# Decoder step with routed experts: GpSimd gathers the weights of every second 32-row unit

**Profile.** One profiled execution on the slowest core, in us unless ns is written; L12 is line 12 of the kernel. 1 busy time (PEld: TensorE's weight loads), 2 busy tenths in 40 slices (PEclk: granted clock), 3 DMA queues, 4 the chain that ended last, 5 costly groups with the idle time before them and its releaser, 6 DMA issues. The chain is left out here.

```text
span 2301.0 us, 45405 instructions
## 1 busy us (share of the span) xinstructions
PE 2086.9 (91%) x17456; PEld 1650.6 (72%) x17456; DVE 1393.3 (61%) x2625; ACT 1035.6 (45%) x1648; POOL 810.7 (35%) x932
## 2 busy tenths in 40 slices
PE   7999899899967799999999989999999999999950
PEld 7666667679956799998556567777777777777740
DVE  4678555422077545453575468787777777777616
ACT  3355434322144233332121056766676766676612
POOL 0112211000043000000144237667767666667644
PEclk9999999999978799999999999999999999999975
DMA  4000333311010455443124269999999999999984
GB/s 159 14 1 1 111 152 136 99 63 46 1 56 3 139 172 197 137 151 99 37 88 163 85 219 328 322 337 308 312 330 324 324 315 326 308 327 322 312 283 177
DMA packets 102270, 418.92 MB, mean 182 GB/s; under 512 B 25285, under 2 KB 35278, under 8 KB 72194
## 3 DMA queue, kind: packets, MB, share of 16 engines
q1 hardware_dynamic: 63362, 319.92, 38.4%
q0 software_dynamic: 38512, 96.46, 16.3%
q10 hardware_dynamic: 288, 1.05, 0.1%
HBM read 371.04 MB, written 59.96 MB: 187 GB/s over the span
## 5 line engine op out<-in xcount | busy, mean ns | idle before, releaser
L2616 PE MATMUL banks<-split 128*128 128x512 f32 x1536 | 367.6, 395 | 0.0
L2806 DVE TENSOR_TENSOR split<-mix,split 128x2048 fp32r<-128x2048 f32 x128 | 292.4, 2286 | 117.0 <-ACT split L2717 111.7
L2524 POOL DMA_INDIRECT y_rows<-mix x128 | 323.4, 2527 | 96.7 <-issue 81.1
L2616 PEld LDWEIGHTS banks<-split 128*128 128x128 f32 x1536 | 283.3, 188 | 70.0 <-issue 12.9
L2717 ACT CAST split<-mix 128x2048 fp32r<-128x2048 f32 x128 | 244.0, 1908 | 0.1
L1997 POOL DMA_INDIRECT slot_table<-route x72 | 69.4, 964 | 460.1 <-DVE route L2235 440.6
L1771 PE MATMUL banks<-merge_split 128*128 128x368 f32 x1152 | 201.6, 332 | 4.6 <-DVE merge_split L1836 4.6
L1771 PEld LDWEIGHTS banks<-merge_split 128*128 128x128 f32 x1152 | 195.5, 190 | 5.1 <-DVE merge_split L1836 5.0
L2637 PE MATMUL banks<-split 128*128 128x512 f32 x768 | 187.3, 393 | 4.6 <-DVE split L2806 4.6
L2637 PEld LDWEIGHTS banks<-split 128*128 128x128 f32 x768 | 145.7, 190 | 35.1 <-DVE split L2806 4.8
L2469 POOL DMA_INDIRECT hq<-x_rows,mix x124 | 139.4, 1124 | 76.1 <-POOL mix L2461 55.2
(11 more groups left out here) (414 smaller groups left out, 3966.1 us busy)
## 6 DMA issues: line engine op xcount, KB each, us to landing
mix<-in_w_exp_down SPq DMA_DIRECT2D x70, 1024.0 KB, 7.2
mla<-in_w_exp_gate SPq DMA_DIRECT2D x35, 1024.0 KB, 7.8
mla<-in_w_exp_up SPq DMA_DIRECT2D x35, 1024.0 KB, 10.9
mix<-in_w_exp_gate SPq DMA_DIRECT2D x35, 1024.0 KB, 8.4
mix<-in_w_exp_up SPq DMA_DIRECT2D x35, 1024.0 KB
raw<-in_w_merge SPq DMA_DIRECT2D x32, 768.0 KB, 4.4
merge_rest<-in_w_merge SPq DMA_DIRECT2D x15, 768.0 KB, 4.3
raw<-in_w_cols SPq DMA_DIRECT2D x11, 512.0 KB, 4.8
```

Source lines behind the costliest of these rows:

```text
L2524: pool.indirect_dma_start(out=dst, in_=src[:, s], in_offset=None, compute_op=ALU.add, out_offset=bass.IndirectOffsetOnAxis(ap=si[:, s, 2 * ...
L2616: ins = pe.matmul(PS[:, MBANK].rearrange("p (j n) -> p j n", j=2), xr[:, a, k], wr[:, s, GATE:UP + 1, b, DEXP * k:DEXP * (k + 1)], start=( ...
L2806: dve.tensor_tensor(parts(s, j)[:, LO], raw[s][j], parts(s, j)[:, HI].bitcast(F32), ALU.subtract).then_inc(parted[j], 1)
```

**Old kernel.**

- median of three runs: 2303.22 us (2302.84 to 2307.69)
- profiled execution, its time: 2302.95 us
- its span in the profile: 2301.0 us
- TensorE busy: 2086.9 us (91%)
- VectorE busy: 1393.3 us (61%)
- GpSimd busy: 810.7 us (35%)
- products of the first unit start: 2196.9 us
- last stage's first load is issued: 2255.70 us

**Computes.**

```python
def swiglu(x, w_gate, w_up, w_down):
    return (jax.nn.silu(x @ w_gate) * (x @ w_up)) @ w_down

def moe(x, lp):
    scores = jax.nn.sigmoid((x @ lp['router_w']).astype(jnp.float32))
    _, idx = lax.top_k(scores + lp['router_bias'].astype(jnp.float32), TOP_K)
    ...
    w_g, w_u, w_d = lp['w_exp_gate'], lp['w_exp_up'], lp['w_exp_down']

    def expert_block(args):
        xb, e = args
        return swiglu(xb, w_g[e], w_u[e], w_d[e])

    y_rows = lax.map(expert_block, (rows.reshape(n_blocks, MOE_BLOCK, D), block_e)).reshape(R, D)
    y = y_rows[dest] * gate.reshape(A)[order][:, None].astype(x.dtype)
    routed = jax.ops.segment_sum(y, tok, num_segments=N)
    return routed + swiglu(x, lp['w_sh_gate'], lp['w_sh_up'], lp['w_sh_down'])
```

**Patch.** In the loop over the units, the weights of odd units are no longer loaded by SyncE but gathered by GpSimd, by an indirect DMA with one row number for each of 128 partitions (8 KB a row). The row numbers are made in the routing stage: the expert's number times 128 plus the partition's, and past the bound where a unit is empty, so that such a gather moves no rows. The first two units keep their loads on SyncE, and TensorE's first pass is taken out of its loop, since it waits on other semaphores.

```diff
@@ -1912,6 +1912,8 @@
     ob, row0, cols = arena.take(EXPERTS), arena.take(2, EXPERTS), arena.take(2, 8)
     mini_cols = arena.take(4)
     evens, pair_row = arena.take(MINIS // 2), arena.take(MINIS // 2)
+    mini_wide = spill.rearrange("p a e -> p (a e)")[:, 0:4 * 128].rearrange("p (c u) -> p c u", c=4)
+    mini_at = spill.rearrange("p a e -> p (a e)")[:, 4 * 128:4 * 128 + MINIS]
     w_in, c_in, bf_ready = sem("o_w"), sem("o_c"), sem("o_bf")
     x_in, x1_out = [sem("o_x0"), sem("o_x1")], sem("o_out")
     mix_full, sum_ready, var_ready, rooted, x1_ready = sem("o_mix"), sem("o_sum"), sem("o_var"), sem("o_root"), sem("o_x1r")
@@ -2113,7 +2115,7 @@
             shared(2, n)
         pe.wait_ge(cols_ready, 1)
         for c in range(4):
-            ins = pe.transpose(PS[0:1, 7, 128 * c:128 * (c + 1)], mini_cols[:, c:c + 1], S.ident)
+            ins = pe.matmul(PS[:, 7, 128 * c:128 * (c + 1)], mini_wide[:, c], S.ident, start=True, stop=True)
         ins.then_inc(tab_full, 1)
         pe.wait_ge(h_ready, 1)
         for n in range(NCH):
@@ -2275,9 +2277,8 @@
             own.link(dve.tensor_tensor(cols[:, z, 3:4], m, cols[:, z, 1:2], ALU.subtract))
             own.link(dve.tensor_tensor(cols[:, z, 3:4], cols[:, z, 3:4], cols[:, z, 2:3], ALU.add))
             ins = dve.tensor_scalar(mini_cols[:, 2 + z:3 + z], cols[:, z, 3:4], float(LAYERS), None, ALU.min)
-            if z == 0:
-                own.link(ins)
-        ins.then_inc(cols_ready, 1)
+            own.link(ins)
+        dve.tensor_copy(mini_wide, mini_cols.unsqueeze(2).to_broadcast([128, 4, 128])).then_inc(cols_ready, 1)
 
         own.link(dve.scalar_tensor_tensor(pair_row[0:1], evens[0:1], ob[0:1, EXPERTS - 1:EXPERTS], ones[0:1], ALU.is_lt, ALU.mult,
                                           accum_out=cols[0:1, 0, 7:8]))
@@ -2287,6 +2288,10 @@
         dve.wait_ge(tab_full, 1)
         own.link(dve.memset(X.ent_mini.rearrange("p m w -> p (m w)"), 0.0))
         dve.tensor_copy(X.blocks_i[0:1].rearrange("p a m -> p (a m)"), PS[0:1, 7, 0:2 * MINIS]).then_inc(blocks_ready, 1)
+        own.link(dve.tensor_scalar(mini_at, PS[:, 7, MINIS:2 * MINIS], LAYERS - 0.5, 4.0 * EXPERTS * 128, ALU.is_gt, ALU.mult))
+        own.link(dve.scalar_tensor_tensor(mini_at, PS[:, 7, 0:MINIS], 128.0, mini_at, ALU.mult, ALU.add))
+        own.link(dve.tensor_scalar(mini_at, mini_at, pid[:, 0:1], None, ALU.add))
+        own.link(dve.tensor_copy(X.mini_rows, mini_at))
         shared_hidden(1)
         def quarters():
 
@@ -2333,6 +2338,7 @@
         at = FREE + 5 * DM
         d0 = mix[:, at:at + 2 * DM]
         self.ent_rest = mix[:, at + 2 * DM:at + 2 * DM + entries].rearrange("p (n w) -> p n w", w=2)
+        self.mini_rows = mix[:, at + 2 * DM + entries:at + 2 * DM + entries + MINIS].bitcast(I32)
         self.x_rest = self.small.take(2, 4, REST)
         self.raw = [[g0, u0, d0], [g1, u1, d1]]
         self.xg = hq[:, 0:2 * DM].rearrange("p (s n) -> p s n", s=2)
@@ -2342,6 +2348,7 @@
         self.mini_gi, self.mini_si, self.mini_w = self.picks.take(2, 2), self.picks.take(2, 2), self.picks.take(2)
         self.mini_in = S.keep("e_mi")
         self.blocks_i = self.picks.take(2, MINIS).bitcast(I32)
+        self.mini_row = self.picks.take(2).bitcast(I32)
         self.raw_in = [[S.keep(f"e_{n}{s}") for s in range(2)] for n in ("wg", "wu", "wd")]
         self.xg_in, self.wi_ready = ([S.keep(f"e_{n}{s}") for s in range(2)] for n in ("xg", "wi"))
         self.ent_in, self.gi_ready = S.keep("e_en"), S.keep("e_gi")
@@ -2378,7 +2385,8 @@
     LASTP = EXPERTS // 2 - 1
     ent_mini, mini_gi, mini_si, mini_w = X.ent_mini, X.mini_gi, X.mini_si, X.mini_w
     mini_x, mini_factor = [sem("e_mx0"), sem("e_mx1")], [sem("e_mw0"), sem("e_mw1")]
-    mini_gpick, mini_spick = sem("e_mg"), sem("e_ms")
+    mini_gpick, mini_spick, mini_rpick = sem("e_mg"), sem("e_ms"), sem("e_mp")
+    odd_in = [sem(f"e_od{j}") for j in range(3)]
     mini_out = [sem("e_mo0"), sem("e_mo1")]
     mini_index, mini_full, mini_copied = (sem("e_m" + n) for n in ("q", "f", "c"))
     mini_free = [sem("e_mr0"), sem("e_mr1")]
@@ -2444,14 +2452,13 @@
             weights(s, DOWN, first[s])
         pairs = mini_pairs(sp)
         with sp.Fori(1, pairs) as it:
-            for s in range(2):
-                m = 2 * it + s
-                e = expert(m)
-                sp.wait_ge(rest_full, EXPERTS - 1 + m)
-                weights(s, GATE, e)
-                weights(s, UP, e)
-                sp.wait_ge(mini_copied, m + 1)
-                weights(s, DOWN, e)
+            m = 2 * it
+            e = expert(m)
+            sp.wait_ge(rest_full, EXPERTS - 1 + m)
+            weights(0, GATE, e)
+            weights(0, UP, e)
+            sp.wait_ge(mini_copied, m + 1)
+            weights(0, DOWN, e)
 
     @block.gpsimd
     def _(pool):
@@ -2495,13 +2502,33 @@
             pool.wait_ge(mini_spick, m + 1)
             pool.wait_ge(mini_copied, m + 3)
             pool.sem_inc(passed, 1)
+            if s:
+                odd_rows(1, m + 2, m + 1)
+                odd_weights(1, DOWN)
             pool.indirect_dma_start(out=X.y_quarters, in_=y_rest[:, s], in_offset=None, compute_op=ALU.add,
                                     out_offset=bass.IndirectOffsetOnAxis(ap=mini_si[:, s, 0:1].bitcast(I32), axis=0),
                                     bounds_check=4 * T - 1, oob_is_err=False).then_inc(mini_out[s], 16)
 
+        def odd_rows(a, m, count):
+
+            pool.tensor_copy(X.mini_row[:, a:a + 1], X.mini_rows[:, bass.ds(m, 1)]).then_inc(mini_rpick, 1)
+            pool.wait_ge(mini_rpick, count)
+            pool.sem_inc(passed, 1)
+
+        def odd_weights(a, j):
+            src = I[("w_exp_gate", "w_exp_up", "w_exp_down")[j]].rearrange("e p n -> (e p) n")
+            pool.indirect_dma_start(out=raw[1][j], out_offset=None, in_=src,
+                                    in_offset=bass.IndirectOffsetOnAxis(ap=X.mini_row[:, a:a + 1], axis=0),
+                                    bounds_check=EXPERTS * 128 - 1, oob_is_err=False).then_inc(odd_in[j], 16)
+
         def mini(s, it, first=False):
             m = 2 * it + s
             mini_gather(s, m + 2)
+            if s:
+                pool.wait_ge(rest_full, EXPERTS + 1 + m)
+                odd_rows(0, m + 2, 2 * it + 1)
+                odd_weights(0, GATE)
+                odd_weights(0, UP)
             pool.wait_ge(h_made, 2 * EXPERTS + 1 + m)
             pool.sem_inc(passed, 1)
             mini_factors(s, m + 2)
@@ -2563,6 +2590,8 @@
         for s in range(2):
             pool.wait_ge(mini_out[s], 16 * pairs)
             pool.wait_ge(mini_x[s], 16 * pairs + 16)
+        for j in (GATE, UP, DOWN):
+            pool.wait_ge(odd_in[j], 16 * pairs)
 
     @block.tensor
     def _(pe):
@@ -2688,24 +2717,32 @@
                 ins = pe.transpose(PS[:, XBANK[0], 128 * c:128 * (c + 1)], xg_rest[:, s, 128 * c:128 * (c + 1)], S.ident)
             ins.then_inc(xrest_full, 1)
 
-        def mini(s, it):
+        def mini_weights(s, it, j, first):
+            if first or s == 0:
+                pe.wait_ge(raw_in[j][s], 16 * (EXPERTS // 2 + it + 1))
+            else:
+                pe.wait_ge(odd_in[j], 16 * it)
+
+        def mini(s, it, first=False):
 
             m = 2 * it + s
             pe.wait_ge(xrest_copied, EXPERTS + 1 + m)
             for j in (GATE, UP):
-                pe.wait_ge(raw_in[j][s], 16 * (EXPERTS // 2 + it + 1))
+                mini_weights(s, it, j, first)
             rest_products(s)
             mini_turn(*ahead(s, it, 1))
             pe.wait_ge(h_made, 2 * EXPERTS + 1 + m)
             pe.transpose(PS[:, HBANK, 2 * MAIN:3 * MAIN], h_rest, S.ident).then_inc(hT_full, 1)
             pe.wait_ge(mini_copied, m + 2)
             pe.wait_ge(hr_parted, EXPERTS + 1 + m)
-            pe.wait_ge(raw_in[DOWN][s], 16 * (EXPERTS // 2 + it + 1))
+            mini_weights(s, it, DOWN, first)
             down_rest_products(s).then_inc(mini_full, 1)
 
         mini_turn(0, 0)
+        for s in range(2):
+            mini(s, 0, first=True)
         pairs = mini_pairs(pe)
-        with pe.Fori(0, pairs) as it:
+        with pe.Fori(1, pairs) as it:
             for s in range(2):
                 mini(s, it)
```

**Outcome.** New time over old: 1.008, so slower.

The changed kernel takes 2318.27 us, median of 9 runs (2309.05 to 2325.36). The kernel before, run again beside it, takes 2296.87 us, median of 9 runs (2291.83 to 2307.69). The ratio is 1.008, with a 95% interval of 1.0061 to 1.0099: 0.8% of 2296.87 is 18 us. The two medians lie 21.4 us apart.

What follows compares the result with a forecast made beforehand. The prediction took GpSimd's chain of unit writes to bound the loop: units 2 to 3 need 11.5 us instead of 9.3, units 4 to 5 11.5 instead of 5.5, plus 8 us, giving 2311 us, range 2304 to 2318.

Steps and rivals of the forecast that it cites:

- GpSimd hands the work on from unit to unit, and the issues lie on the path: Loop over units: GpSimd writes a unit's rows only when the write before landed; issues add 8 us to the path.
- Some 6 us of GpSimd for each odd unit: Odd units' turns: two copies (0.2 us each), two waits (about 0.9 us), three gathers of 1.08 us, plus gaps.
- The first wait ends some 5 us sooner, because 2 MB of unit 3's weights no longer start ahead of it: GpSimd's 8.51 us wait before unit 0's write: ends 5 us sooner, as unit 3's 2 MB start only behind that write.
- The write of unit 2 comes about when it did: Units 0 to 2: odd-unit issues eat the 5 us gained, so unit 2 is written about when it was.
- The queueing: Loop over units: the write of unit 1 queues behind the weights of units 3 and 4; no separate time given.
- the gain that was to pay for the issues: Before unit 0's write: the first wait ending some 5 us sooner, eaten by GpSimd's issues behind unit 0.
- The weights of the empty unit, 3 MB, some 8 us of transfers: Unit 5, the last and empty one: its 3 MB load is removed, about 8 us of transfers at 366 GB/s.
- Under 0.5 us in the routing stage: Routing stage: an added broadcast copy and four small VectorE operations, mostly under TensorE's products, cost under 0.5 us.

**Why the prediction was right in direction and short in size.**

Main cause: the loop over units is a chain on GpSimd, in which each unit's write waits for the one before, and the change puts the issue of three gathers into this chain in every second unit, the empty one too. With those gathers issued but emptied, and all weights loaded by SyncE as before, the stretch from the first unit's write to the last stage grew from 42.0 to 53.4 us, by 11.5 us; the kernel was 0.51% slower (0.27% to 0.74%). With the full change the loop over units, from its first product to the last stage's first load, grew by 16.5 us, from 58.8 to 75.3. Most of what is left is the write of unit 1 (units are counted from 0), which stood behind 3 MB of gathers in GpSimd's queue and took 13.3 us to land: from it to the write of unit 2 were 14.7 us, against 10.2 with the gathers emptied. Late weights alone do not explain this: in the kernel before, with the empty unit's weights left out and unit 3's held back on SyncE's queue until as late as the gathers, unit 1's write landed in 8.3 us and the kernel took as long as before (ratio 0.9993, 0.9971 to 1.0015).

The forecast was 2311 us, 8 us more than the 2303.22 known then, in a range of 2304 to 2318. The measured median is 2318.27 us, just past the top of the range, and against the kernel before in the same comparison the loss is 0.8%, 18 us. Slower was right; the size was about half. The 8 us were 2.2 from the write of unit 2 to that of unit 3 and 6 from unit 4's to unit 5's, with nothing lost up to unit 2's write. Measured were 10.5 us up to that write, 0.8 and 4.5 in those two steps, and 0.8 at the end. That the two steps were put too high, at 8.2 for 5.3, hid part of the miss by luck. Step by step:

- *GpSimd hands the work on from unit to unit, and the issues lie on the path.* Right. The write of unit 5, an empty unit, came 10.03 us after that of unit 4 instead of 5.49, with no byte to gather in that turn.
- *Some 6 us of GpSimd for each odd unit.* The work itself was 5.8 us a turn with its gaps, but as a loss of time the term was too high: 4.5 to 4.8 us in the turns of units 1 and 5, where GpSimd had hardly waited before. From unit 2 to 3, where the forecast added 2.2 us, it was 0.8, since before the change GpSimd waited there 4.20 us for a write to land.
- *The first wait ends some 5 us sooner, because 2 MB of unit 3's weights no longer start ahead of it.* This step failed. Unit 0's write started 16.84 us after unit 0's products before, and 17.34 after. In the three kernels that load unit 3's weights early it was 16.8 to 19.2 us, in the three that load them late 17.3 to 19.0. Before the change the 2 MB were issued from 2204.07 us on, after the two writes being waited for (2198.2 and 2200.1 us) and behind the 3 MB of unit 2 in SyncE's queue. The wait ended as the last of unit 2's loads landed (2212.65 and 2212.7 us before, 2202.30 and 2201.9 after), so taking away what stood behind them freed nothing. Whether unit 2's loads hold the writes up no run shows.
- *The write of unit 2 comes about when it did.* This failed with it, and is the larger part of the miss. It came 10.5 us later (42.17 against 31.70 us from unit 0's products): 0.5 at the start, 4.8 of issues between the writes of units 0 and 1, which no earlier wait paid back, and 5.2 between those of units 1 and 2, where unit 1's write landed behind the gathers (13.3 us instead of 8.1). The queueing was named in the forecast, but it was given no time of its own, and the gain that was to pay for the issues wasn't there.
- *The weights of the empty unit, 3 MB, some 8 us of transfers.* Removing those alone from the kernel before gave 2.4 us from the first write to the last stage, with a ratio of 0.9988 (0.997 to 1.0005), so the time is not clear of none. That shortened the landing of one write, that of unit 2, from 8.0 to 3.7 us, and the write of unit 4 then waited for ScalarE's copy of its products.
- *Under 0.5 us in the routing stage.* Right: the shared expert's last products there start at 1295.12 us before and 1295.13 after.

The Trainium skill, page "DMA: Bandwidth & Descriptors", section "SWDGE vs HWDGE vs iDMA", says that GpSimd's software-made DMAs have one queue, and that each DMA engine takes turns between that queue and those that the hardware-made DMAs of SyncE and ScalarE feed. The traces agree: unit 1's write took 13.3 us to land behind gathers in its own queue, 8.3 us beside loads on SyncE's, and 5.6 us with the gathers put behind it. (That last kernel, with the write ahead of the gathers, was no faster than the change, 2318.68 us: the gathers then started 4.4 us later, and TensorE waited 10.83 us for unit 3's weights.) The Trainium skill, same page, section "Issuing engines are not separate DMA queues", calls the time to initiate a DMA usually small beside the DMA itself. Here the three issues of 1.0 us each, with the copies and waits for their row numbers, put 4.5 us into GpSimd's chain in a turn whose gathers move nothing and land in 2.1 us, where SyncE issues a load in 0.35 us.

The end of the loop, from unit 5's write to the last stage, is 0.8 us longer after (7.97 against 7.20), and with all the gathers emptied too (7.94). No run isolates why.

**What to carry to other kernels.**

Before work is moved to an engine "with time to spare", see whether that engine carries a chain from unit to unit: GpSimd was busy 35% of the span, and still 4.5 to 4.8 of the 5.8 us of work in a turn went into the time wherever it had hardly waited before. Before a wait for a DMA is said to shrink, look at the issue times and queues, and not only at the bytes in the window: here the 2 MB issued after the awaited write, and behind other loads, were worth nothing, while leaving out 3 MB, two of them issued ahead of a write, brought its landing from 8.0 to 3.7 us. And gathers past the bound saved the bytes, but not their issue. A small write that others wait for stood badly behind 3 MB in the same queue, but putting it first gained nothing here either, as the gathers were then late.

**What the runs showed of the hardware that was not expected.**

- An indirect gather whose rows all lie past the bound cost GpSimd the same 1.0 us as one of 1 MB. It still raised its semaphore, 2.1 us after its issue with the DMA engines nearly idle, and up to 7.1 us after it in the run where all nine were empty and SyncE's loads kept the engines busy.
- GpSimd waited 7.8 to 9.4 us ahead of unit 0's write in all six traces: 7.8 to 9.4 where unit 3's weights were loaded early, 8.6 to 9.4 where they were loaded late. In five of the six the wait ended within 0.4 us of the landing of unit 2's last load, in the sixth 1.8 us behind it. No run isolates why the two go together.
